# Eight half tiles of the modulation moved from the out projection to the convolution's projection

**Trace summary.** How to read it: one execution, slowest core, us unless ns; L and a number is a source line. 1 busy time by engine, 2 the same in 40 slices (tenths; PEclk the granted TensorE clock), 3 DMA queues, 4 the chain that set the end, 5 groups by cost and what they waited for, 6 DMA issues and landing times.

```text
span 2465.1 us, 42380 instructions
## 1 busy us (share of the span) xinstructions
PE 2409.5 (98%) x14850; PEld 2141.2 (87%) x14850; DVE 1772.9 (72%) x2868; ACT 1165.1 (47%) x1671; POOL 0.2 (0%) x4
## 2 busy tenths in 40 slices
PE   8999999999999999999999998899999999999998
PEld 8998899888888888889988977588888888888887
DVE  5676678798878888889766454456777567766775
ACT  5454444555445554445523332345655444444453
POOL 0000000000000000000000000000000000000000
PEclk9999999999999999999999999999999999999999
DMA  7775566689778877787467522044565555555654
GB/s 263 278 277 179 189 221 238 224 273 296 262 246 278 290 271 236 267 283 239 161 217 235 184 69 69 26 143 142 193 194 189 187 179 195 182 194 177 194 185 135
DMA packets 142644, 508.97 MB, mean 206 GB/s; under 512 B 15824, under 2 KB 19408, under 8 KB 142160
## 3 DMA queue, kind: packets, MB, share of 16 engines
q1 hardware_dynamic: 142544, 507.60, 61.5%
HBM read 505.44 MB, written 2.10 MB: 206 GB/s over the span
## 4 chain that ended last, share of the span: by engine, by line
PE 92%; DVE 4%; ACT 1%; DMA 1%; issue 1%; SPq 0%; DVEq 0%; ACTq 0%
PE ps L1034 42%; PE ps L1036 20%; PE ps L1059 7%; PE ps L1060 7%; PE ps L1061 7%; PE ps L1385 1%; PE ps L1033 1%; PE ps L1089 1%; PE ps L1091 1%; PE ps L1090 1%; DVE lo L1512 1%; ACT hi L557 1%; DMA raw<-in_stream 1%; PE ps L1203 0%; PE ps L1395 0%
## 5 line engine op out<-in xcount | busy, mean ns | idle before, releaser
L1512 DVE TENSOR_TENSOR lo<-raw,hi 128x1024 fp32r<-128x1024 f32 x754 | 916.1, 1221 | 488.6 <-ACT hi L557 486.1
L557 ACT ACTIVATE hi<-raw 128x1024 fp32r<-128x1024 f32 x754 | 795.8, 1059 | 847.4 <-PE ps L1036 465.4
L1034 PE MATMUL ps<-hs,hi 128*128 128x512 f32 x2880 | 1001.1, 394 | 2.4 <-DVE hs L1587 1.8
L1036 PE MATMUL ps<-hs,lo 128*128 128x256 f32 x2700 | 763.4, 283 | 0.0
L1034 PEld LDWEIGHTS ps<-hs,hi 128*128 128x128 f32 x2880 | 530.1, 188 | 113.5 <-issue 2.9
L1036 PEld LDWEIGHTS ps<-hs,lo 128*128 128x128 f32 x2700 | 508.6, 188 | 8.1
L1034 PE MATMUL ps<-hid,hi 128*128 128x512 f32 x1192 | 413.4, 394 | 0.0
L1036 PE MATMUL ps<-hid,lo 128*128 128x256 f32 x1114 | 314.6, 282 | 0.0
L1034 PEld LDWEIGHTS ps<-hid,hi 128*128 128x128 f32 x1192 | 218.8, 188 | 45.2
L1059 PE MATMUL ps<-xs,hi 128*128 128x258 f32 (+2 forms) x784 | 228.1, 291 | 11.5 <-DVE lo L1512 11.5
L1537 DVE SCALAR_TENSOR_TENSOR wm<-wm,cbx 128x1024 f32<-128x1024 f32 x192 | 233.9, 1218 | 1.4 <-DMA wm<-in_mod_stream 1.4
(11 more groups left out here) (314 smaller groups left out, 2964.7 us busy)
## 6 DMA issues: line engine op xcount, KB each, us to landing
raw<-in_stream SPq DMA_DIRECT2D x754, 512.0 KB, 4.2
wm<-in_mod_stream SPq DMA_DIRECT2D x192, 512.0 KB, 4.6
h<-in_tokens SPq DMA_DIRECT2D x4, 544.0 KB, 8.5
cx<-in_ctx_tokens SPq DMA_DIRECT2D x6, 256.0 KB, 6.0
out_tokens<-h SPq DMA_DIRECT2D x3, 512.0 KB, 2.9
cbx<-in_c_rows SPq DMA_DIRECT2D x1, 1024.0 KB, 12.8
cbc<-in_c_rows SPq DMA_DIRECT2D x1, 1024.0 KB, 5.4
na<-in_na_bias SPq DMA_DIRECT2D x1, 1024.0 KB, 4.9
```

The lines of the kernel that those rows point to most:

```text
L557: act.activation(hi[:, slot, :], raw[:, slot, :], ACT.Copy).then_inc(hi_done, 1)
L1034: ins = pe.matmul(both, hi[:, slot, w], pair, start=kt == 0, stop=kt == last_k)
L1036: ins = pe.matmul(ps[:, bank, 0:NX], lo[:, slot, w], x_hi, start=False, stop=False)
L1512: dve.tensor_tensor(lo[:, slot, :], raw[:, slot, :], hi[:, slot, :].bitcast(F32), ALU.subtract)\
```

**Starting point.**

| | before |
|---|---|
| time, median of 3 runs | 2465.03 us (2463.58 to 2466.05) |
| time of the profiled execution | 2466.68 us |
| its span in the profile | 2465.1 us |
| TensorE (PE) busy | 2409.5 us (98%) |
| VectorE (DVE) busy | 1772.9 us (72%) |
| ScalarE (ACT) busy | 1165.1 us (47%) |
| chain of waits that ended last: share of PE / DVE | 92% / 4% |
| dots with `c` (L1537) | 192, 1218 ns each |
| `lo` splits (L1512) | 754, 1221 ns each |

**Reference program.**

```python
def hybrid_mixer(h, w_in, b_f, conv_w, out_gain, w_out):
    z = h @ w_in
    ...
    attn = forgetting_attention(q, k, v, log_f)
    conv = gate_b * short_conv(gate_c * hc, conv_w)
    y = rmsnorm(concatenate([attn, conv]), out_gain)      # by groups of 128
    return y @ w_out

def second_block(x, c, ctx, c_ctx, w_mod, b_mod, ...):
    mod_in, modc_in = silu(c), silu(c_ctx)
    sh1, sc1, gt1, sh2, sc2, gt2 = split(mod_in @ w_mod + b_mod, 6)
    csh1, csc1, ... = split(modc_in @ w_mod + b_mod, 6)    # two of the six are used
    ...
```

**Modification.** Conv1 has 12 halves, numbered 0 to 11. In its halves 4 to 11 a half tile is now also done at chunk 0 of the half, beside those at chunks 1 and 2: eight half tiles (four tiles) more. In out1 the twelve positions of half tiles of `c` alone become four (10, 14, 18, 22); the four of both kinds stay. The host packs the modulation's matrix in the new order; the total work is the same.

```diff
-           Layer("conv1", 1, 12, 4, x_at=tuple(4 * _hf + _j for _hf in range(12) for _j in (1, 2))),
-           Layer("out1", 1, 8, 4, x_at=(9, 10, 11, 13, 14, 15, 17, 18, 19, 21, 22, 23), ctx_at=(12, 16, 20, 24))]
+           Layer("conv1", 1, 12, 4, x_at=tuple(4 * _hf + _j for _hf in range(12) for _j in ((1, 2) if _hf < 4 else (0, 1, 2)))),
+           Layer("out1", 1, 8, 4, x_at=(10, 14, 18, 22), ctx_at=(12, 16, 20, 24))]
```

**Estimate beforehand.** TensorE was taken to set the pace nearly everywhere, except in out1, where VectorE is full. From 2465.0 us, 8.3 us of waits and low clock go and 0.5 us of new waits come: 2457.2 us, range 2454.8 to 2461.0 us.

**Outcome.** New time over old: 0.9968, so close to no change.

The kernel after takes 2456.75 us (median of 11 runs, 2454.52 to 2460.36) against 2465.14 us before (11 runs, 2461.86 to 2471.49): 8.4 us less, ratio 0.9968 with a 95% interval of 0.9959 to 0.9976, which is 5.9 to 10.1 us. (Each ratio here is taken over all the runs, so it is not exactly the quotient of the two medians.)

What follows compares the result with a forecast made beforehand.

Steps and rivals of the forecast that it cites:

- The time: Whole kernel: 2457.2 us, between 2454.8 and 2461.0 us; chance 0.84 of being faster by over 0.2%.
- The gain in the stage: Out1: four TensorE waits for `lo`, 6.6 us, and 1.7 us of low clock go, 8.3 us in all.
- VectorE has not made `lo` in time, as it is full.: Out1: VectorE is busy 4.96 of 5 us, so TensorE waits four times for `lo`, 6.6 us in all.
- VectorE's budget in out1: Per out1 half: VectorE's work falls from 12.8 to about 10.3 us, against TensorE's 10.9 us, so it keeps up narrowly.
- The price in conv1: Conv1: one more dot per half, at most 1.4 us; VectorE busy about 17.5 of 20 us, TensorE unbroken.
- The 0.5 us set aside for new waits: Conv1, or left in out1: an allowance of 0.5 us for new waits, subtracted from the gain.
- The way to a slower kernel: Conv1: added dots delay splits or group norms in eight halves by 1.3 us, 10.4 us: 2467 us; chance of slower 0.03.

**Why the prediction was right, and where its reason was too simple.**

The stage out1 is counted here from its own first matmul to the next layer's first. The main cause of the 8.4 us is that out1 had more work for VectorE than fits beside TensorE's pace, together with the half tiles' own loads; moved to conv1, the same work fits. The number that shows it: with eight of its multiplies cut from 1024 to 16 columns and everything else left, the stage out1 fell from 104.0 to 98.3 us, and TensorE's waits for the low parts of the weights from 6.6 to 2.7 us (the timed medians fell by 4.0 us, from 2466.22 to 2462.18). The whole change brings the stage to 94.7 us and those waits to zero.

- **The time.** 2457.2 us was forecast, 2456.75 us measured; the range of 2454.8 to 2461.0 us holds it. That the two lie 0.5 us apart is in part luck: the interval of the measured gain runs from 5.9 to 10.1 us, and in the stage itself the forecast net gain of 7.8 us was 1.5 us too small.
- **The gain in the stage.** It was put at 6.6 us of waits and 1.7 us of low clock, 8.3 us. Both went entirely, and the stage is 9.3 us shorter. The term was 1.0 us too small. The starts of the matmuls show what was missing. The counted waits leave out a part of each stall, because they run from a matmul's end as the profile gives it, 0.28 us after its start, while unbroken starts lie 0.12 us apart: by starts the four stalls cost 7.3 us and not 6.6. The second start after each stall came 0.1 us late, 0.4 us in all, and the low clock cost 1.5 us and not 1.7. The Trainium skill says under "Tensor Engine Instruction (MATMUL, LD_WEIGHTS)" in Perfetto Trace Analysis that the reported end of a matmul is computed from its size and isn't observed. The gaps between starts fit that; no run here shows the real ends.
- **"VectorE has not made `lo` in time, as it is full."** This step was incomplete. The eight multiplies explain 5.7 us of the 9.3 when they are cut from the kernel before, and only 3.6 us when sweeps of the same size are put back into the kernel after. The rest comes from what left with them. With the multiplies already cut, shrinking the eight loads from 512 KB to 8 KB took another 2.2 us. The last 1.4 us are the loads' places in the issuing queue, the four closings of the tiles and the leftovers of the cut multiplies together, and they weren't parted. The prediction named only VectorE's work and gave the loads no term. The change moved both at once, so its sum survived; had it moved the multiplies alone, 8.3 us would have been too much by 2.6 us in the stage.
- **VectorE's budget in out1.** 12.8 us before and 10.3 us after for each half of 10.9 us were forecast, narrow but enough. That held: VectorE was busy for 19.93 and 18.02 of 20 us in two windows of the kernel after, 95% over both, as 10.3 of 10.9 us would be, and TensorE waited for no `lo`.
- **The price in conv1.** One dot per half was forecast to fit, from 15.0 of 20 us busy to about 17.5, without a new wait. It was 17.17 us in the same window, VectorE's busy time from 180 to 358 us rose by 131.0 - 121.0 = 10.0 us, and TensorE's waits in conv1 stayed at 0.2 us. The 0.5 us set aside for new waits weren't needed. Out1 began at 357.2 and 358.0 us in the two kernels with the dots added and at 356.5 to 358.3 us in the six without them, so they cost nothing that can be told from this scatter.
- **The way to a slower kernel**, the added dots holding up conv1 by 10.4 us in all, did not come about.

Two rivals are smaller parts and not the main cause. One is the order in the issuing queue, where a half tile's load that waits for its buffer holds up the stream's load behind it. With multiplies and loads both cut to 16 columns and their places kept, ScalarE still waited 25.6 us for the stream, but the stage was only 1.4 us longer than after the change. Letting the stream go first, by putting the half tiles' loads two positions later, made the kernel slower (2470.06 against 2466.22 us), and so did a queue of their own on GpSimd (2471.06 against 2464.86 us): VectorE then waited 6.6 and 6.2 us for half tiles instead. GpSimd also took longer to issue a load (0.53 against 0.33 us), so that run doesn't show the order alone. The Trainium skill says under "Rules for kernel authors" in DMA: Bandwidth & Descriptors that spreading loads over several issuing engines doesn't add bandwidth, because they run on the same 16 DMA engines. The run fits that: from 400 to 450 us the DMA engines moved 289 GB/s with two queues and 313 GB/s with one. The other rival is the volume of the loads: cut by itself, it gave 2.4 us of the stage.

The parts don't add up in one way: the eight multiplies cost 3.6 us alone, and 5.7 us beside the loads. Of the difference, 1.5 us is the low clock, which the sweeps alone didn't bring back. Why exactly the loads and the work make each other worse was read from the waits and not isolated.

**What to carry to other kernels.**

Background work that an in-order engine does between the steps of a pipeline should be spread by the room that the stage leaves it: compare that engine's work per step with the pace of the engine that bounds. Where it is above, the engine falls behind, and once the buffers between the two are used up the bounding engine stalls (here four times between 411 and 454 us). In the roomier stage beside it the same work cost nothing that could be measured. And count what moves with it. Here the multiplies were worth 3.6 to 5.7 of the stage's 9.3 us, depending on what stood beside them, and the rest belonged to the loads, their places in the queue and the closings. Changing only who waits first made things worse. Look one step back at what the late engine's supplier waits for, but test it before blaming it: ScalarE's 28.4 us of waits looked like the larger loss and were not. And read the loss of a stage from the starts of its matmuls, as the sum of the counted waits can be too small.

**What the runs showed that was not expected.**

- The granted clock fell only after some stalls, and their length alone didn't decide. In the kernel before it was 0.66 of full speed after a wait of 2.4 us, as a mean over 5 us that lies between the levels of 1.2 and 2.4 GHz, and 1.00 after a wait of 2.1 us some 28 us later. With the loads cut it was 0.83 over 10 us after a wait of 1.9 us, and with the loads two positions later it was 1.00 after a wait of 2.8 us. In the three kernels whose longest wait for `lo` in out1 was 1.2 or 1.3 us, it stayed at 1.00 there all through.
- ScalarE's waits for the stream's loads are nearly free where VectorE has room. With both multiplies and loads cut they were 25.6 us, and TensorE waited only 1.2 us.
- VectorE did not get slower with more to do: the mean multiply in out1 took 1218 ns before and after, and 1221 ns beside the sixteen loads that GpSimd issued.
